# A two-block transformer kernel: modulation pieces, index scores and top-64 rounds are put elsewhere in the order of work

**Trace summary.** The page is one execution under the profiler, slowest core; times in us unless marked ns, Lnnn a source line. Parts: engine busy times, 40 slices in busy tenths (PEclk is TensorE's granted clock), DMA queues, the critical chain, the costliest instruction groups (busy, mean ns, idle before and its releaser), DMA issues.

```text
span 1805.1 us, 21997 instructions
## 1 busy us (share of the span) xinstructions
PE 1722.6 (95%) x8926; PEld 1436.9 (80%) x8926; DVE 1166.1 (65%) x1598; ACT 897.3 (50%) x1251; POOL 7.5 (0%) x20
## 2 busy tenths in 40 slices
PE   3999999999989999999999979999999999999998
PEld 2798787878867888888888857888888889778887
DVE  6888788888756764465546876555565545675553
ACT  2445544365666544454435556444454445574442
POOL 0000000000000000000000000000000000000000
PEclk8999999999999999999999989999999999999999
DMA  9768487876612664555455413545555556335551
GB/s 389 294 259 314 182 326 297 329 273 237 274 71 94 245 225 170 199 198 187 169 204 184 153 50 126 190 175 193 203 188 181 183 197 243 115 132 189 174 196 48
DMA packets 54117, 363.43 MB, mean 201 GB/s; under 512 B 5744, under 2 KB 8944, under 8 KB 13056
## 3 DMA queue, kind: packets, MB, share of 16 engines
q1 hardware_dynamic: 52256, 351.47, 53.2%
q0 software_dynamic: 1760, 10.56, 1.5%
HBM read 360.95 MB, written 1.05 MB: 201 GB/s over the span
## 4 chain that ended last, share of the span: by engine, by line
PE 86%; DVE 7%; ACT 3%; DMA 2%; issue 1%; SPq 0%; ACTq 0%; DVEq 0%
PE pp L597 82%; DVE low L1726 2%; DMA raw<-in_w 2%; PE pp L847 2%; DVE raw L1739 1%; PE pp L779 1%; ACT wh L1252 1%; DVE hf L1870 1%; PE pp L923 1%; DVE hl L1726 1%; ACT Pb L1485 0%; DVE x L1729 0%; DVE tb L1726 0%; ACT PT L1494 0%; ACT tb L1451 0%
## 5 line engine op out<-in xcount | busy, mean ns | idle before, releaser
L1726 DVE TENSOR_TENSOR low<-raw,wh 128x2048 fp32r<-128x2048 f32 (+3 forms) x331 | 636.4, 1938 | 360.1 <-ACT wh L1252 359.9
L1252 ACT ACTIVATE wh<-raw 128x2048 fp32r<-128x2048 f32 (+3 forms) x337 | 534.9, 1605 | 436.3 <-PE pp L597 304.6
L597 PE MATMUL pp<-wh,hh 128*128 128x512 f32 x1312 | 522.5, 398 | 24.8 <-ACT wh L1252 21.4
L597 PE MATMUL pp<-low,hh 128*128 128x512 f32 x1312 | 514.3, 392 | 3.3 <-DVE low L1726 3.1
L597 PE MATMUL pp<-wh,hl 128*128 128x512 f32 x1312 | 507.6, 392 | 3.7 <-DVE hl L1726 3.7
L597 PEld LDWEIGHTS pp<-wh,hh 128*128 128x128 f32 x1312 | 248.2, 189 | 81.1 <-ACT wh L1252 22.2
L597 PEld LDWEIGHTS pp<-wh,hl 128*128 128x128 f32 x1312 | 247.6, 189 | 58.2 <-DVE hl L1726 5.7
L597 PEld LDWEIGHTS pp<-low,hh 128*128 128x128 f32 x1312 | 248.3, 189 | 54.7 <-DVE low L1726 5.1
L597 PE MATMUL pp<-wh,hidh 128*128 128x512 f32 x592 | 232.1, 392 | 0.0
L597 PE MATMUL pp<-wh,hidl 128*128 128x512 f32 x592 | 230.6, 390 | 0.0
L597 PE MATMUL pp<-low,hidh 128*128 128x512 f32 x592 | 230.6, 389 | 0.0
(11 more groups left out here) (200 smaller groups left out, 1179.7 us busy)
## 6 DMA issues: line engine op xcount, KB each, us to landing
raw<-in_w SPq DMA_DIRECT2D x314, 1024.0 KB, 4.8
raw<-in_w SPq DMA_DIRECT2D x24, 768.0 KB, 4.4
gain<-in_w POOLq DMA_DIRECT2D x6, 512.0 KB, 4.8
bT<-in_rel POOLq DMA_DIRECT2D x1, 2048.0 KB, 11.2
cst<-in_csts POOLq DMA_DIRECT2D x1, 1029.0 KB, 9.7
xT<-in_xT SPq DMA_DIRECT2D x1, 1024.0 KB, 7.5
wsT<-in_ws POOLq DMA_DIRECT2D x1, 1024.0 KB, 13.8
binr<-in_bin POOLq DMA_DIRECT2D x1, 1024.0 KB, 17.5
```

The lines of the kernel that those rows point to most:

```text
L597: return e.matmul(out, lhsT, rhs, start=start, stop=stop, skip_group_check=True)
L1252: q.then_inc(e.activation(wh[j % NW][:, c], raw[i % NRAW][:, c], ACT.Copy), s_wh, (j, part))
L1726: return e.tensor_tensor(out, a, b, op)
```

**Starting point.**

| what | value |
|---|---|
| time, median of 3 | 1806.84 us (1805.16 to 1807.95) |
| profiled execution | 1806.84 us, span 1805.1 us |
| TensorE matmul (PE) busy | 1722.6 us, 95% |
| VectorE (DVE) busy | 1166.1 us, 65% |
| ScalarE (ACT) busy | 897.3 us, 50% |
| mean granted TensorE clock | 0.983 |
| DMA | 363.43 MB, mean 201 GB/s |

**Task.**

```python
# first block, layer 1 (forget attention); each layer is modulated by c
mod = silu(c) @ ada_w[layer] + ada_b[layer]
sh_m, sc_m, g_m, sh_f, sc_f, g_f = jnp.split(mod, 6, axis=-1)
h = modulate(rms_norm(x, pre_mix_g[layer]), sh_m, sc_m)
y = fox_mixer(h, b_w_qg[j], b_q_norm_g[j], b_w_o[j], k, v, dcum)     # k, v from shared_kv
x = x + g_m[:, None, :] * rms_norm(y, post_mix_g[layer])
h = modulate(rms_norm(x, pre_ffn_g[layer]), sh_f, sc_f)
...
# second block, even mixer: x is (1, 256, 1024)
a_q, a_k, a_v, b_q, b_k, b_v, i_q, i_k, i_w = jnp.split(h @ w_in, EVEN_SPLITS, axis=-1)
a_q, a_k, b_q, b_k, i_q, i_k = (apply_rope(t, ...) for t in ...)
o_a = diff_attention(a_q, a_k, a_v, lam, subln, lambda_init)         # 4 heads, two softmaxes each
# dsa_attention: 8 index heads choose 64 keys for each query
rel = relu(einsum('bqhd,bkd->bqhk', i_q, i_k)); score = einsum('bqhk,bqh->bqk', rel, i_w)
score = where(chunk mask, score, -inf);  _, idx = lax.top_k(score, 64)
o_b = softmax attention of b_q over the chosen b_k, b_v
m = concatenate([o_a, o_b], -1) @ w_out
```

**Modification.** The order of work is changed in four places, and no operation is added or removed. (1) Eight modulation pieces stand behind weight pieces 72 to 75 (the last of the second gate group, and the output projection) and no longer behind 60 to 69 (key, value, query and gate groups). (2) The second query/key group (`aqk`, 1) with its rotary embedding comes ahead of the index scores, which are interleaved with the value group (`bv`, 0) in its place. (3) The eight top-64 rounds ahead of the even attention go into its fill, one in each of 16 fill steps where there was one in every second. (4) Behind the fill's mark "b", VectorE's limit is all pieces and no longer the first output projection group, and the catching up behind the fill is dropped.

```diff
-    marks = [(0, 0), (4, 0), (18, 12), (26, 12), (46, 28), (54, 36), (60, 36), (70, 44), (82, 44), (92, 48)]
+    marks = [(0, 0), (4, 0), (18, 12), (26, 12), (46, 28), (54, 36), (72, 36), (76, 44), (82, 44), (92, 48)]
@@ TensorE
             whole("aqk", 0, h(7), (s_sq, (("rope", "aqk", 0),)), between=idx_rest)
+            whole("aqk", 1, h(7), (s_sq, (("rope", "aqk", 1),)), between=lambda: rope(("rope", "aqk", 0), "64", 4, misc))
...
-            steps = group("aqk", 1, h(7), (s_sq, (("rope", "aqk", 1),)))
-            for qb, jj, n in ((1, 0, 2), (1, 1, 2), (0, 0, 2), (0, 1, 2)):
+            steps = row_group("bv", 0, h(7), (s_sideact, ("v", "bv", 1)))
+            for qb, jj, n in ((1, 0, 2), (1, 1, 2), (0, 0, 1), (0, 1, 1)):
                 index_scores(qb, jj)
                 for _ in range(n):
                     next(steps)
                 if (qb, jj) == (1, 0):
-                    rope(("rope", "aqk", 0), "64", 4, misc)
+                    rope(("rope", "aqk", 1), "64", 4, misc)
             run(steps)
-            rows("bv", 0, h(7), (s_sideact, ("v", "bv", 1)), between=lambda: rope(("rope", "aqk", 1), "64", 4, misc))
@@ ScalarE
             rope_copy("aqk", 0, (s_side, ("rope", "aqk", 0)))
+            ahead.group("aqk", 1)
+            rope_copy("aqk", 1, (s_side, ("rope", "aqk", 1)))
             for qb in (1, 0):
                 nk = 128 * (qb + 1)
-                if qb == 0:
-                    ahead.first("aqk", 1)
...
-            rope_copy("aqk", 1, (s_side, ("rope", "aqk", 1)))
-            ahead.group("bv", 0)
+            ahead.first("bv", 0)
@@ VectorE, even_fill
                     for i in range(8):
                         next(steps)
-                        if i % 2:
-                            top64(i % 4 // 2)
+                        top64(i % 2)
                         yield
...
-                ahead.limit = of_group[("even_out", 0)][-1] + 1
+                ahead.limit = len(pieces)
                 yield "b"
@@ VectorE, the even mixer
             ahead.group("aqk", 0, between=idx_rest)
+            ahead.group("aqk", 1, between=lambda: rope("aqk", 0, "64", 4, aq[:, :, :], 0.125))
...
                     if (qb, j) == (1, 3):
-                        rope("aqk", 0, "64", 4, aq[:, :, :], 0.125)
-                    if (qb, j) == (1, 7):
-                        ahead.first("aqk", 1)
+                        rope("aqk", 1, "64", 4, ak[:, :, :], 1.0)
...
-            for i in range(4):
-                top64(1 - i % 2)
-            ahead.group("bv", 0, between=lambda: rope("aqk", 1, "64", 4, ak[:, :, :], 1.0))
-            for i in range(4):
-                top64(1 - i % 2)
+            ahead.first("bv", 0)
             ahead.limit = of_group[("bqk", 1)][-1] + 1
...
             fill.finish()
-            ahead.limit = len(pieces)
-            ahead.next("even_out", 0)
             y_first("even_out")
```

**After the run.** Change in run time: +0.66%.

The changed kernel took 1818.95 us (median of 6, 1813.96 to 1819.66), the kernel before 1805.70 us beside it (1804.99 to 1807.95): ratio 1.0066, 95% interval 1.0053 to 1.0080. It is slower by 12 us by the ratio and 13 us by the medians. The profiled execution took 1818.1 us with a span of 1816.3 us.

A forecast was written before the change was run, and what follows sets the result against it. The prediction took TensorE, busy for 95% of the span, to bound the kernel. Its terms, -2.5 - 0.5 + 3.5 + 1.5 + 1 = +3 us, on 1806.8 gave about 1810 us, range 1800 to 1819.

The forecast's parts named there:

- Reduces in the softmax chain: Forget attention: 16 moved reduces of 1.22 us, two in a row holding up a softmax step, cost 3 to 4 us.
- What the key/value stretch gives back: Key/value stretch and the boundary ahead of it: without the eight modulation pieces, 2 to 3 us come back.
- Top-64 rounds in the fill: Fill of the even attention: eight more rounds, 6.4 us of VectorE, cost 1 to 2 us.
- The step that failed: Even attention: VectorE coming late lengthens TensorE's three waits for normalised probabilities, 7.2 us in all; charged 1 to 2 us.
- The half microsecond booked for the new order: Ahead of the even attention: earlier rotary work and index scores beside the value group return at most 1 us, summed as -0.5.
- Low halves in the selected half of the attention: Even attention, 1065 to 1088: some eight quarters of some 0.6 us enter a ScalarE and VectorE chain; charged 1 us.
- nothing of them comes back behind the attention: In 1090 to 1100 the moved low halves return nothing, since TensorE is 10.00 of 10 us busy.
- The rival named in the prediction: Forget attention takes the reduces free, key/value boundary returns 1.94 us and more; time 1802, chance of faster 0.30.

**Why the prediction was right in its direction, and which terms missed.**

The prediction was 1810 us (1800 to 1819), slower, by a sum of +3 us. The kernel took 1818.95 us, ratio 1.0066: the direction held, the time lies inside the range by 0.05 us, and the sum was too small by four times. That the time still fell into the range is luck, as the largest part of it was in no term.

- **Main cause: a wait at the boundary behind the output projection, which the sum did not hold at all.** The prediction priced the moved modulation pieces as VectorE's time only. They also are items of a load stream with a ring of seven buffers. Put among the last gate piece and the output projection, they stand in the ring where the next feed-forward's first weights would be waiting, and the loads of these start only when TensorE has finished the second piece of the projection's first group, at 560.05 us. The second of them takes 8.27 us, ScalarE waits for it in program order ahead of the norm, and TensorE stands still for 7.6 us. From the last scores of the forget attention to the last turning (transpose) of the normalised rows it is 44.6 us, against 35.9 before: +8.7 us. The 1.1 us above the wait is the clock: the eight turnings behind it take 1.95 us, against 0.90 before, at a granted clock that has fallen to 0.52. With the pieces moved alone the kernel took 1816.26 us beside 1807.29 (+9 of the 12 us); with the same pieces two weight pieces earlier, 1806.60 us and no such wait; with the 16 reduces taken out but the loads in place, the wait was 7.6 us again. So it is the buffers, not VectorE's reduces.
- **Why the load took 8.27 us.** In the kernel before a 1 MB load lands after 4.8 us (median). Here three loads are issued within 1.3 us, as the buffers of the other two were free by then and SyncE issues in order; the first lands after 4.7 us, the second, which ScalarE waits for, after 8.27 us, and the DMA engines are 85% busy at 336 GB/s in 560 to 568 and 94% at 382 GB/s in 568 to 580. The Trainium skill, page "DMA: Bandwidth & Descriptors", section "Specifications", gives 435 GB/s as the ceiling of the fabric; the trace comes out close to it, at 415 to 437 GB/s in the full slices of 1.5 us around this wait (once 446 in a slice of 2 us). That the loads share the rate is read from these rows and was not tested apart.
- **Reduces in the softmax chain, charged 3 to 4 us: about right.** In the changed kernel 12 of the 16 ran in the forget attention, the last four right behind it. Taking all out of the kernel with the pieces moved brought 4.6 us by the medians (1816.26 beside 1807.29, against 1811.02 beside 1806.68) and shortened the forget attention from 73.0 to 68.6 us, 4.4 us. This stretch varies by itself: 68.2 to 71.7 us in three kernels with the pieces at their old place, 71.0 to 73.0 in four with the reduces in it. And only part of the 4.4 us is a wait: TensorE waits for the normalised probabilities of this attention for 3.5 us with the reduces and for 1.9 us without, while its granted clock in the stretch is 0.91 with them and 0.95 without. How much of the lower clock is their doing is open, as one kernel with them had 0.98 and one without the move 0.91.
- **What the key/value stretch gives back, booked as 2 to 3 us: too small.** The forget attention began at 471.6 to 474.0 us in the five kernels with moved pieces, and at 477.5 to 480.1 in the three others: 5.8 us by the means (473.0 and 478.8). TensorE idled in more than the one row that was read: in 400 to 480 it is 3.3 us busier after, and its clock goes from 0.98 to 1.00.
- **Top-64 rounds in the fill, charged 1 to 2 us: wrong, it was nothing.** With only the new order and the rounds the kernel took 1807.04 us beside 1807.29, ratio 0.9999. The step that failed took VectorE's arrival at TensorE's three waits for the normalised probabilities as late by the added work. Those waits stay 7.2 us with the rounds in: VectorE used up its slack (12.72 to 17.58 us busy in 1040 to 1060), and the first of them stands behind a rotary embedding that comes after the rounds (on the chain of waits TensorE turns the rotary operand until 1055.7, then VectorE forms the rotated keys and the mask, at the same times to 0.1 us in both kernels). Eight rounds of 0.79 us are also 6.3 us and not 6.4, which changes nothing. The half microsecond booked for the new order is there: the stretch from the last turning at the feed-forward's start to the first scores of this attention was 0.4 to 0.9 us shorter in the two kernels with the new order than in the six without, too little to show in the times.
- **Low halves in the selected half of the attention, charged 1 us: too small.** Alone it cost 3.7 us (1810.97 against 1807.29, ratio 1.0020). The count and size were right, eight quarters of 0.6 us, 5.1 us; the prediction saw that the chain runs through VectorE there, but charged only a fifth of them, and 3.0 of the 5.1 us lie on the chain of waits (low halves 4.8 us of it, against 1.8 before). That nothing of them comes back behind the attention was right: from its last product to the next attention's first scores it is 434.5 to 434.6 us in all eight kernels. In the profiled execution TensorE also is at a granted clock of 0.50, that is 1.2 GHz, from 1070 to 1085 us, where the kernel before is back at 1.00 (2.4 GHz) by 1075. That is not the low halves' doing alone: the kernel with the pieces moved and the conversion put behind the norm at the earlier boundary, which does not have them here, was at 0.50 from 1070 to 1090 too, and took 33.3 us for this half against 30.0. Single executions of the kernel with the limit lifted lie between 1805.56 and 1816.11 us, with mean clocks of 0.982 and 0.976. The Trainium skill, page "TensorE: Matmul & The Clock Gate", section "What's actually happening", has the engine at half clock by default and released by activity; the trace agrees, as the clock falls behind a stretch with gaps (1.51 of 5 us busy in 1060 to 1065 before, then 0.50 in 1065 to 1070) and rises behind a full one (5.00 of 5 us busy in 1080 to 1085 with the limit lifted, then 0.70, from 0.50).

The parts add up by the medians: 9.0 for the modulation pieces, 3.7 for the limit and -0.3 for the rest make 12.4 us, against 12 to 13 measured for the whole. By events in the trace of the kernel with the pieces moved alone, the 9.0 us are made up so: -5.8 (start of the attention against the mean of the three) + 3.5 (73.0 against 69.5) + 8.6 (44.5 against 35.9) = 6.3 us up to the boundary. Another 1.5 us arises in the first half of the even attention, whose program is the same (36.3 us before, 37.8 in this kernel; 37.6 to 37.8 in all four kernels with the pieces at the new place and 36.3 in the four others). It is the clock: eight equal products there take 2.01 us before, at 1.00, and 3.69 us in this kernel, at 0.54. Why the clock is low at that point in just these four is open. A remainder of about 1 us is within the spread of single executions.

The rival named in the prediction, that VectorE's idle half takes the reduces for free and the key/value boundary gives back what it lost, happened in its second half only: the reduces were not free. With the pieces two places earlier, where the boundary is spared, gain and price cancel, at 1806.60 us.

**What to carry to other kernels.**

A piece of work that moves in a load stream moves its buffer too. Count, for the first weights behind a barrier (a norm, a boundary), which item stands one ring length ahead of them, and when that one is released; if it is released only at the end of the stage before, the load is exposed, whatever the busy shares say. An engine with idle time can take more work for nothing where another is full (the top-64 rounds), and pays for most of it where it is a link of a serial chain (3.0 of 5.1 us of the low halves), so look at the chain, not at the share. And an engine that serves two consumers needs both in its order: with ScalarE's conversion of the next weights moved from ahead of the norm to behind all of it, TensorE's wait of 7.6 us for the norm went, and one of 8.1 us for the converted weights came, though their loads had landed some 10 us earlier.

**What the runs showed of the hardware that was not expected.**

The time of a stretch with gaps goes with the granted clock, and that differs where the program does not: the forget attention took 68.6 us from first to last scores at a clock of 0.96 (480 to 560) in the kernel before, and 71.7 us at 0.91 in the kernel with only the limit lifted, where nothing was changed up to there. Differences of 3 us in one stretch of one trace are therefore no evidence by themselves, which is why the main shares above rest on medians or on stretches that repeated (35.9 us at the boundary in three kernels, 44.5 to 44.6 in three others).
